# A decoder layer with 32 experts: experts in two sweeps with the last projection between the downs, and decay level products that stream second halves

## What was changed

Three things change together.

- The first 31 experts no longer run gate, up and down in one pass. A first sweep does their gate and up products and keeps each expert's hidden rows (`hid(m)`) and combining weights (four experts' in one transposed tile). The windows from number 31 on stay a loop with gate, up, down and combining; with these inputs it runs once. Then a second sweep goes over the output in four stages of 512 columns, each of 8 tiles of down weights (four experts side by side, three in the last tile of a stage). One combining matmul per tile and half of the tokens sums four experts and accumulates in PSUM over the stage.
- When a stage's 512 columns of the sum stand, they are transposed and split, and their part of the last projection (8 bites, all 2048 outputs, partial sums kept in `x_t`) is run between the downs of the next stage. The last stage's part runs after the last tile. Its gate and the final norm follow, and the product with the final gain moves from VectorE to GpSimd.
- The decay level products stream only the queries in second halves (64 columns instead of 128 each).

The diff, cut to its core:

```diff
+SWEPT = EXPERTS - 1
+GROUP = 4
+STAGES = D // 512
+PER_STAGE = EXPERTS // GROUP
+TILES_DOWN = STAGES * PER_STAGE
+PER_BLOCK = 8
+BITES_IN_TILE = {2: (0,), 3: (1, 2), 4: (3,), 5: (4,), 6: (5, 6), 7: (7,)}
...
+        tile_slots = (slot_e, slot_b, slot_c)
...
# loads
+            for m in range(4, SWEPT):
+                slot, landed_in = ((slot_c, c_in), (slot_e, e_in))[m % 2]
+                sp.wait_ge(gate_done, m - 1)
+                load_gate(m, slot, landed_in)
+                slot, landed_in = ((slot_d, d_in), (slot_b, b_in))[m % 2]
+                sp.wait_ge(up_done, m - 1)
+                load_up(m, slot, landed_in)
...
+            for n in range(TILES_DOWN):
+                if n == 0:
+                    sp.wait_ge(gate_done, ended + (SWEPT - 1))
+                elif n == 1:
+                    sp.wait_ge(up_done, ended + (SWEPT - 1))
+                else:
+                    sp.wait_ge(tile_done, max(n - 2, 1))
+                c, g = divmod(n, PER_STAGE)
...
+                if c and g in (1, 2, 5, 6):
+                    load_piece(4 * (c - 1) + (1, 2, 5, 6).index(g))
+            sp.wait_ge(tile_done, TILES_DOWN - 2)
             for n in range(4):
+                sp.dma_start(slot_c[:, 2048 * n:2048 * (n + 1)], ple_pieces[4 * (STAGES - 1) + n]).then_inc(end_in[n], 16)
...
# GpSimd
+            for v in range(2 * STAGES):
+                n, t = v // 2, v % 2
+                at = t * D + 512 * n
+                pool.wait_ge(s["p_out"], v + 1)
+                tt(times_g[:, at:at + 512], y_t[t][:, 512 * n:512 * (n + 1)], g_fin[:, 512 * n:512 * (n + 1)],
+                   ALU.mult).then_inc(s["times_g_ready"], 1)
...
# VectorE
+            def z_part(c, n):
+                dve.wait_ge(bite_used, DENSE + PER_BLOCK * c + 2 * n + 2)
+                for t in range(TT):
+                    z, bank = x_t[t][:, 512 * n:512 * (n + 1)], product_bank(n, t)
+                    (tt(z, z, bank, ALU.add) if c else nc.vector.tensor_copy(z, bank)).then_inc(s["z_out"], 1)
...
# TensorE
+            def later(ap, n):
+                return ap.rearrange("p (m two l) -> p m two l", two=2, l=1 << (n - 1))[:, :, 1, :] if n else ap
...
-                            ins = mm(big[:, P * m:P * (m + 1)], k_h[:, h, P * b:P * (b + 1)],
-                                     q_h[:, h, P * b:P * (b + 1)], start=True, stop=True)
+                            ins = mm(later(big[:, P * m:P * (m + 1)], n), k_h[:, h, P * b:P * (b + 1)],
+                                     later(q_h[:, h, P * b:P * (b + 1)], n), start=True, stop=True)
...
+            for m in range(SWEPT):
...
+                hidden_parts(m, gate_home(m), up_home(m), None if m else gate_half)
+                folds(m)
+                if m % GROUP == GROUP - 1 or m == SWEPT - 1:
+                    turn_weights(m // GROUP)
...
+            def down(n):
+                members, w = in_group(n), tile_slots[n % 3]
...
+                if n >= 2:
+                    pe.wait_ge(s["rows_out"], n - 1)
+                if n < TILES_DOWN - 1:
+                    pe.wait_ge(tile_in[n % 3], 16 * (n // 3 + 1))
+                for f in range(FC):
+                    if n == TILES_DOWN - 1:
+                        pe.wait_ge(piece_in[f], 16)
+                    for i in range(members):
+                        at = 512 * (members * f + i)
+                        ins = mm(acc[n % 2][WIN * i:WIN * (i + 1), :], hid(GROUP * (n % PER_STAGE) + i)[:, f, :],
+                                 w[:, at:at + 512], start=f == 0, stop=f == FC - 1)
+                ins.then_inc(tile_done, 1)
...
+            def combine(n):
...
+                for t in range(TT):
+                    mm(mid[:, 512 * t:512 * (t + 1)], weights[rows, g, t, :], rows_sb[n % 2][rows, :],
+                       start=g == 0, stop=g == PER_STAGE - 1).then_inc(s["combined"], 1)
...
+            for n in range(TILES_DOWN):
+                c, g = divmod(n, PER_STAGE)
+                if n == TILES_DOWN - 1:
+                    combine(n - 1)
+                    for b in bites_at(n):
+                        piece_products(b)
+                down(n)
+                if 0 < n < TILES_DOWN - 1:
+                    combine(n - 1)
+                if c and g == 1:
+                    turn_block(c - 1)
+                if n < TILES_DOWN - 1:
+                    for b in bites_at(n):
+                        piece_products(b)
+            combine(TILES_DOWN - 1)
+            turn_block(STAGES - 1)
+            pe.wait_ge(s["z_out"], 8 * (STAGES - 1))
...
+            for half in range(2):
+                for t in range(TT):
+                    end_products(0, half, t)
+            for n in range(1, 4):
+                for t in range(TT):
+                    for half in range(2):
+                        end_products(n, half, t)
```

More of the change, by code:

```diff
@@ L80, in last_bite, with bites_at, in_group @@
         else FIRST_OUT + (block - N_IN - N_UP + 1) * IN_BITES - 1)
+def bites_at(tile):
+    c, g = divmod(tile, PER_STAGE)
+    return tuple(PER_BLOCK * (c - 1) + q for q in BITES_IN_TILE.get(g, ())) if c else ()
+def in_group(tile):
+    return IN_LAST if tile % PER_STAGE == PER_STAGE - 1 else GROUP
 TURNED_BLOCKS = (0, 1, 2, 3, 8, 9, 10, 11)
@@ L194, in build_layer @@
         logit_rows = work[:, 1024 + DC * 36:1280 + DC * 36]
-        y_sb = work[:, :]
+        weights = work[:, :].rearrange("p (g t s) -> p g t s", g=PER_STAGE, t=TT)
         slot_a = over("slot_a", ring_at[0], 0, 2 * HALF, F32)[:, :]
@@ L410, in _ @@
             sp.wait_ge(s["tab_ready"], 1)
[L411 to L415, removed]
+            ended = sp.value_load(tab[0:1, PASSES:PASSES + 1], min_val=2, max_val=MAX_PASSES - EXPERTS + 2)
+            with sp.Fori(1, ended) as k:
+                e = sp.value_load(tab[0:1, bass.ds(k + (SWEPT - 1), 1)], min_val=0, max_val=EXPERTS - 1)
+                sp.wait_ge(gate_done, k + (SWEPT - 1))
@@ L521, in hi_dense, with hi_piece, hi_end, block_hi @@
                 hi(ring[h % RING][:, at:at + BITE], g % BUFS, g - BUFS + 1 if g >= BUFS else None)
[L523 to L538, removed]
+            def hi_piece(b):
+                i, at = b // 2, BITE * (b % 2)
+                if b % 2 == 0:
+                    act.wait_ge(ple_in[i % 2], 16 * (i // 2 + 1))
+                if b >= 2:
+                    act.wait_ge(bite_used, DENSE + b - 1)
+                nc.scalar.activation(piece_bite(b)[0], piece_ring[i % 2][:, at:at + BITE], ACT.Copy).then_inc(hi_ready, 1)
+            def hi_end(q):
+                if q == 0:
+                    act.wait_ge(tile_done, TILES_DOWN - 1)
+                if q % 2 == 0:
+                    act.wait_ge(end_in[q // 2], 16)
+                nc.scalar.activation(end_bite(q)[0], slot_c[:, BITE * q:BITE * (q + 1)], ACT.Copy).then_inc(hi_ready, 1)
+            def block_hi(c):
+                act.wait_ge(s["hT_bank"], c + 1)
+                if c:
+                    act.wait_ge(bite_used, DENSE + PER_BLOCK * c)
+                for j in range(4):
+                    nc.scalar.activation(h3_hi[:, j, :], turned_bank(j), ACT.Copy,
+                                         scale=learnt("g_ple")[:, 4 * c + j:4 * c + j + 1]).then_inc(s["hT_hi_out"], 1)
+            def turned_hi(gain):
+                for j in range(DC):
+                    if j in (0, 2):
                         act.wait_ge((x_first_in, x_in[0])[j // 2], 16)
@@ L755, in _ @@
[L755 to L758, removed]
-            gate_out(last)
-            up_out(last)
-            turned_weights(last)
-            silu(last)
-            for n in range(4):
-                act.wait_ge(piece_done, n + 1)
-                nc.scalar.activation(y_sb[:, 512 * n:512 * (n + 1)], big[:, 512 * n:512 * (n + 1)],
-                                     ACT.Copy).then_inc(s["rows_act"], 1)
@@ new lines, in _ @@
+            window_rows(0)
+            for m in range(SWEPT):
+                if m == PROJECT_AT:
+                    for v in range(2, 8):
+                        projected_out(v)
+                sweep_pass(m)
+                if m % GROUP == GROUP - 1 or m == SWEPT - 1:
+                    turned_weights(m // GROUP)
+            act.wait_ge(s["tab_ready"], 1)
+            ended = act.value_load(tab[0:1, PASSES:PASSES + 1], min_val=2, max_val=MAX_PASSES - EXPERTS + 2)
+            with act.Fori(1, ended) as k:
+                loop_pass(k)
@@ L1273, in add @@
[L1273 to L1293 removed]
+                tt(into, silu_v, up_T, ALU.mult).then_inc(s["hid_ready"], 1)
@@ L1295, in _, with loop_add @@
+            def loop_add(k, v):
+                dve.wait_ge(s["filled"], k * 8 + (v + 1))
+                ys = y_t[v % 2][:, 512 * (v // 2):512 * (v // 2 + 1)]
+                tt(ys, ys, big[:, 512 * (v % 4):512 * (v % 4 + 1)], ALU.add).then_inc(s["added"], 1)
             window(0)
             weights_of_first()
-            expert(0, begin=True)
-            expert(1, first=True)
```

(123 more changed lines are left out.)

564 lines of the change are left out of this document (253 added, 311 removed).

## What the kernel has to compute

```python
# hgrn2_mixer, per chunk
diff = b[:, :, :, None, :] - b[:, :, None, :, :]
decay = jnp.where(causal, jnp.exp(jnp.where(causal, diff, 0.0)), 0.0)
scores = jnp.einsum('bhtk,bhsk,bhtsk->bhts', qc, kc, decay)
...
# hier_moe: top-1 group, top-2 experts in it; w_gate, w_up (32, 2048, 512), w_down (32, 512, 2048)
def expert_block(args):
    xr, e = args
    return (jax.nn.silu(xr @ w_gate[e]) * (xr @ w_up[e])) @ w_down[e]
...
# reference, the last steps
x = x + hier_moe(rmsnorm(x, norm_ffn_g[i]), ...)
hp = rmsnorm(x, norm_ple_g[i])
x = x + jax.nn.sigmoid(hp @ w_ple_gate[i]) * (p[i] @ w_ple_proj[i])
return rmsnorm(x, norm_final_g)
```

## The kernel as it stood

| | before |
|---|---|
| time, median of 3 runs | 1750.98 us (1750.75 to 1753.53) |
| profiled execution: its own time | 1754.53 us |
| profiled execution: span | 1752.7 us |
| mean granted TensorE clock | 0.96 |
| TensorE matmul busy | 1610.0 us (92%) |
| VectorE busy | 789.2 us (45%) |
| ScalarE busy | 523.4 us (30%) |
| GpSimd busy | 7.6 us |
| DMA moved | 559.06 MB, mean 319 GB/s |
| chain of waits that ended last | PE 60%, DMA 36% |

### One profiled run, no edit

One profiled execution on the slowest core, in us unless ns is written; L12 is line 12 of the kernel. 1 busy time (PEld: TensorE's weight loads), 2 busy tenths in 40 slices (PEclk: granted clock), 3 DMA queues, 4 the chain that ended last, 5 costly groups with the idle time before them and its releaser, 6 DMA issues.

```text
span 1752.7 us, 21357 instructions
## 1 busy us (share of the span) xinstructions
PE 1610.0 (92%) x8734; PEld 977.2 (56%) x8734; DVE 789.2 (45%) x1137; ACT 523.4 (30%) x753; POOL 7.6 (0%) x6
## 2 busy tenths in 40 slices
PE   8999999999999999999888888989888988888997
PEld 6888888888888888733333333333333332333486
DVE  5466676555554575453323333323333323332565
ACT  7543334445544344311110101011101011101364
POOL 0000000000010000000000000000000000000000
PEclk9999999999999999999998989889989889998999
DMA  9544435354455577699999999999999999999951
GB/s 386 212 149 163 169 145 192 144 192 179 158 217 214 191 278 313 266 391 406 431 432 431 432 433 433 432 431 418 431 432 432 431 431 431 431 434 432 378 192 63
DMA packets 28417, 559.06 MB, mean 319 GB/s; under 512 B 3280, under 2 KB 3664, under 8 KB 5584
## 3 DMA queue, kind: packets, MB, share of 16 engines
q1 hardware_dynamic: 28224, 558.31, 77.0%
q10 hardware_dynamic: 144, 0.04, 0.0%
HBM read 556.24 MB, written 2.10 MB: 319 GB/s over the span
## 4 chain that ended last, share of the span: by engine, by line
PE 60%; DMA 36%; ACT 1%; DVE 1%; issue 1%; SPq 0%; DVEq 0%; ACTq 0%
DMA arena<-in_w_gate 34%; PE acc L1448 12%; PE acc L1449 12%; PE acc L1450 12%; PE acc L1665 10%; PE big L1696 2%; PE big L1448 2%; PE big L1450 2%; PE big L1449 2%; PE big L1503 1%; DMA slot_b<-in_w_up 1%; PE big L1727 1%; PE big L1626 1%; DMA ring<-in_halves 1%; PE mid L1650 1%
## 5 line engine op out<-in xcount | busy, mean ns | idle before, releaser
L889 DVE TENSOR_TENSOR bite_lo<-ring,bite_hi 128x1024 fp32r<-128x1024 f32 x239 | 293.7, 1245 | 212.7 <-ACT bite_hi L507 212.1
L507 ACT ACTIVATE bite_hi<-ring 128x1024 fp32r<-128x1024 f32 x239 | 252.2, 1059 | 287.9 <-PE acc L1450 280.6
L1448 PE MATMUL acc<-bite_hi,hT_hi 128*128 128x512 f32 x832 | 328.4, 395 | 9.5 <-DVE bite_lo L876 6.4
L1449 PE MATMUL acc<-bite_hi,hT_lo 128*128 128x512 f32 x832 | 324.6, 390 | 0.0
L1450 PE MATMUL acc<-bite_lo,hT_hi 128*128 128x512 f32 x832 | 324.4, 390 | 0.0
L1278 DVE TENSOR_TENSOR ring<-ring,big 128x512 f32<-128x512 f32 x240 | 165.2, 688 | 250.3 <-PE big L1696 250.3
L1665 PE MATMUL acc<-arena,small 128*32 128x512 f32 x1024 | 152.5, 751 | 97.8 <-DMA arena<-in_w_gate 95.5
L1696 PE MATMUL big<-work,small 128*128 128x512 f32 x496 | 221.4, 599 | 0.7 <-ACT work L736 0.7
L1448 PEld LDWEIGHTS acc<-bite_hi,hT_hi 128*128 128x128 f32 x832 | 156.6, 188 | 45.3 <-issue 8.4
L1450 PEld LDWEIGHTS acc<-bite_lo,hT_hi 128*128 128x128 f32 x832 | 156.6, 188 | 33.0
L1449 PEld LDWEIGHTS acc<-bite_hi,hT_lo 128*128 128x128 f32 x832 | 156.7, 188 | 31.1
(11 more groups left out here) (297 smaller groups left out, 1429.6 us busy)
## 6 DMA issues: line engine op xcount, KB each, us to landing
arena<-in_w_gate SPq DMA_DIRECT2D x31, 4096.0 KB, 23.4
slot_b<-in_w_up SPq DMA_DIRECT2D x30, 4096.0 KB, 22.7
ring<-in_halves SPq DMA_DIRECT2D x59, 2048.0 KB, 7.8
hT_all<-in_w_down SPq DMA_DIRECT2D x29, 4096.0 KB, 22.8
arena<-in_halves SPq DMA_DIRECT2D x6, 2048.0 KB, 8.0
ring<-in_halves SPq DMA_DIRECT2D x4, 1024.0 KB, 17.7
xtok<-in_x SPq DMA_DIRECT2D x4, 1024.0 KB, 12.5
arena<-in_w_up SPq DMA_DIRECT2D x1, 4096.0 KB, 17.3
```

The source lines that it names most:

```text
L507: nc.scalar.activation(bite_hi[:, BITE * buf:BITE * (buf + 1)], src, ACT.Copy).then_inc(hi_ready, 1)
L889: tt(bite_lo[:, at], ring[g // PER_HALF % RING][:, quarter:quarter + BITE], bite_hi[:, at].bitcast(F32), ALU.subtract).then_inc(lo_ready, 1)
L1448: mm(dst, x_hi, y_hi, start=start, stop=False)
L1449: mm(dst, x_lo, y_hi, start=False, stop=False)
```

## Forecast, written ahead of the run

Weights' DMA was taken to bound the kernel from about 760 us. Last tile near 1671, 9 us to the products, 22 us of them: 1702 against 1743.7; less about 4 us longer end and 2 for clock, saving 36: 1715 us, range 1705 to 1734.

## On the chip

New time over old: 0.9903, so faster.

The changed kernel takes 1735.37 us (median of 4 runs, 1734.97 to 1737.33), beside 1752.01 us for the kernel before on the same chip (4 runs). The ratio is 0.9903 with a 95% interval of 0.989 to 0.9915: 17 us less, where 36 were forecast and 1705 us to 1734 us was the range. The profiled execution has a span of 1733.4 us (before 1752.7), at a mean granted clock of 0.927 (before 0.96).

A forecast was written before the change was run, and what follows sets the result against it.

The forecast's parts named there:

- three quarters of the last projection's products: In the second sweep's stages, 288 projection products were to hide under the DMA: 69 us of TensorE work under 85 us.
- The stream stays the bound: In both sweeps DMA should stay the bound: about 14 us of TensorE work under 19.4, and 69 under 85 us.
- the last weights landing at 1671 us: At the second sweep's end, the last tile lands near 1671 us, with 29 us of projection weights ahead of it.
- 2 us for a clock that is low after waits: An allowance of 2 us in the forecast time for TensorE's clock being low after waits.
- The feared case: Clock sinks to 1.2 GHz in the emptier passes; held in a third of them, near 1800 us; slower given 0.05.
- 9 us from the last tile's landing to the first product of the last block: After the last tile lands, 9 us allowed for its down, combining, addition, transposes and splitting.
- 22 us of last products: At the end of the last projection, 96 products were to take 22 us, ending at 1702 against 1743.7 us.
- 13 us behind the last product: The end behind the products was 9 us, to get about 4 longer by the stored sum's addition and GpSimd's multiplication.
- The level products gain nothing: Streaming fewer columns in the decay level products was to save nothing, as the weight load sets their pace.

## Afterwards

### Why the kernel gained 17 us and not 36

**The main cause of the gain**, as forecast: three quarters of the last projection's products moved from behind the weight stream to beneath it, where TensorE had room. Before, the span went on for 110.3 us after the last down weights had landed (1642.4 to 1752.7). After, it went on for 56.8 us (1676.6 to 1733.4). That is 53.5 us less, against 34.2 us by which the last weights landed later; the difference is the 19.3 us between the two spans. Both sides were shown on the chip. With 216 of the 288 early products (an estimated 49 us of TensorE's work, at 0.227 us each) left out the kernel took 1730.05 us, only 5.3 us less, so they are nearly free where they stand. With the 12.6 MB of early projection weights not loaded it took 1706.84 us, 28.5 us less, so bytes ahead of the last tile cost their full 29 us.

**The main cause of the shortfall** is three terms of the forecast's sum, each some 6 us too small: when the last weights land, how soon TensorE takes them up, and what follows the last product. They come in this order below.

**The stream stays the bound: right, but the last weights landing at 1671 us: wrong, 1676.6.** The stream moved 432 GB/s before and after, in both sweeps. What was not in the sum is the passage from the loop pass to the second sweep, with 395 GB/s over 60 us, a loss of 5.1 us. The third down tile's load is issued when the first tile's down is done, and this down stood behind the loop pass's down and combining, so the load was issued at 1359.5 us, when the queue had all but run empty (301 GB/s from 1350 to 1360 us).

**2 us for a clock that is low after waits: near in size, in part by luck, as the place where it cost was not foreseen.** The feared case, 1.2 GHz in a third of the passes and a time near 1800 us, did not come. In the first sweep the clock fell to 0.83 (0.92 before), a mix of the 1.2 and the 2.4 GHz level. Many gate and up products took 5.2 to 6.6 us where they take 3.64 at full clock. Yet two passes still took 38.8 us (gate products starting at 850.18 and 889.02), the 19.4 us each of their bytes. The lost clock filled idle time. The Trainium skill says in "TensorE: Matmul & The Clock Gate", section "HAM oscillation — how this bites in real kernels", that waits for DMA let the clock fall and that the next products then start slow. The traces agree in most places: with most early products left out, a down took 5.88 us behind a wait of 4.43 us for its tile, and 3.64 us where it followed without a wait; but in the first sweep one up product took 3.64 us behind a wait of 3.49 us. In the sweeps the stream hid all this. At the passage it did not, as TensorE's work sets there when the next load is issued: with a clock of 0.80 the stream moved 395 GB/s, and in two kernels whose edits touch nothing up to there 410 and 411 GB/s, at 0.89 and 0.88. That is about 2 us of the 5.1 (an estimate from the rates), so this cost lies within the late landing. Why the clock differed there is not shown. At the end no slow clock was found: 1.00 from 1670 to 1700 us.

**9 us from the last tile's landing to the first product of the last block: wrong, 15.3 us.** The down, combining, addition, transposes and splitting took 9.7 us, near the 9 given. But the sum let TensorE begin them when the weights landed. It reached them 5.6 us later, at 1682.2, since the order puts three bites of products (36 products, about 9 us with the start of each group) and two combinings behind the down of the tile before. TensorE's load was averaged over a stage, 69 us under 85 (with 31 us of downs, which at 3.6 us for an expert are 28), while the place where its work ended last was the end of the stage, where work bunches. With every early bite and its load one tile sooner, and nothing else changed, the kernel took 1728.33 us, 7 us less; in its profiled execution the last down started 5.5 us sooner after the one before it, and 2.0 us after the last weights.

**22 us of last products: right**, 21.9 us.

**13 us behind the last product: wrong, 19.6 us.** These were the 9 us of before and 4 more. The projection is now cut along its inputs, not its outputs. So all eight blocks of outputs become complete only in the last 22 us, where before seven of the eight were gated and added while products still ran. Each needs the stored sum added, a sigmoid, a multiplication and an addition, and in the middle one followed the other after 2.8 us. The forecast counted what is behind the last product as if the others kept up. The last block's sigmoid started at 1724.2 us, 10.4 us after the last product, and the 9.2 us from there to the end are near the 9.0 of before.

Of these 10.4 us some 6 are the blocks' backlog: VectorE and ScalarE waiting for each other, and GpSimd slowing VectorE. Reordering VectorE's work alone took the wait away and gained nothing (1734.76 us; 51.4 us from the last down to the end, 51.3 in the changed kernel), as multiplications of 0.69 us grew to 1.4 beside GpSimd's. With six of GpSimd's eight multiplications by the final gain left out the stretch took 49.45 us in the old order and 47.4 us in the new. Moving the final gain from VectorE to GpSimd was thus not free. The other 4.2 us (1720.0 to 1724.2) are the square root of the final norm for the first half of the tokens, with two loads of ScalarE's function table, 1.28 us each, which ScalarE does ahead of the last sigmoid. Before, it ran from 1733.6 us on beneath the last 10 us of products. This is read from the traces; no run moved it.

**The level products gain nothing: right.** 32 instructions took 3.68 us with 64 columns and 3.73 us with 128. From the first level to the end of the dense part it was 586.2 us in both kernels (119.44 to 705.59 before, 120.11 to 706.35 after, to the first instruction behind its last products).

The misses sum up: 5.6 us for the landing, 6.3 us for TensorE's late and slightly longer start, 6.6 us for the end, less the 2 us set aside for the clock: 16.5 us. The forecast's terms add up to a span of 1717 us (1671, 9, 22, 13 and 2), and the measured span is 1733.4, 16.4 us more.

### What to carry to other kernels

When work moves beneath a stream, average load under average stream says whether the stream stays the bound; the time is then set by what stands in the queue between the last transfer and the work that needs it, so place the hidden work to be done before that. Cutting a product along its inputs hides it earlier but makes all its outputs complete at once: count the elementwise work of every block behind the last product. Bytes moved ahead of the last needed transfer cost their full price at the stream's rate. And look at the place where one stage of loads hands over to the next: if a load waits there for compute, the stream runs empty, and a slow clock counts.

### What the runs showed of the hardware

Of VectorE's instructions that ran beside GpSimd's, those with both inputs in SBUF grew. A 128 x 512 multiplication of VectorE with both inputs in SBUF took 0.69 us alone and 1.38 to 1.41 us beside GpSimd's multiplication of the same size (1.28 to 1.30 us). A splitting instruction of 128 x 1024, also with both inputs in SBUF, took 1.95 us instead of 1.22. The addition that reads one input from PSUM kept its 0.68 us where it overlapped GpSimd's. The Trainium skill states in "GPSIMD Engine Reference", section "8. Key points", that GpSimd shares its SBUF interfaces with VectorE and that they contend for VectorE's instructions with two SBUF inputs; by that rule the two-input multiplication is the one that suffers, and the trace agrees, with a growth of 0.7 us here. The first such multiplication grew by 1.1 us, beside one of GpSimd's that itself took 2.37 us.

A granted clock of 0.85 from 850 to 1300 us cost no time: the stream moved 431 GB/s, as before at 0.92. Where the next load hung on TensorE's work (the 60 us around the passage to the second sweep), the stream moved 395 GB/s at 0.80 and 410 to 412 at 0.88 to 0.89.
